# Thirty-two sample rows of a projection: a fifth split token tile, or fp32 products in four column tiles

**Trace summary.** How to read it: one execution, slowest core, us unless ns; L and a number is a source line. 1 busy time by engine, 2 the same in 40 slices (tenths; PEclk the granted TensorE clock), 3 DMA queues, 4 the chain that set the end, 5 groups by cost and what they waited for, 6 DMA issues and landing times.

```text
span 1801.4 us, 31891 instructions
## 1 busy us (share of the span) xinstructions
PE 1690.8 (94%) x13112; PEld 1549.3 (86%) x13112; DVE 791.4 (44%) x1298; ACT 697.3 (39%) x1330; POOL 450.5 (25%) x509
## 2 busy tenths in 40 slices
PE   4998997898999999999999889899989999999997
PEld 3887996697999999998999746578778999999996
DVE  4897315537322223245211378655645532223225
ACT  4885333425321232224223355455643431123212
POOL 0000232566100011244113211054536510011114
PEclk9999998999999999999999899979999999999998
DMA  7341622522233223322311755300022223332321
GB/s 249 141 167 47 201 93 78 184 68 88 76 94 94 70 93 94 86 79 94 110 52 47 189 210 210 118 1 2 2 49 72 92 83 84 90 94 74 89 70 50
DMA packets 149621, 174.90 MB, mean 97 GB/s; under 512 B 6332, under 2 KB 141768, under 8 KB 146664
## 3 DMA queue, kind: packets, MB, share of 16 engines
q1 hardware_dynamic: 138488, 112.19, 20.8%
q0 software_dynamic: 8800, 60.11, 9.3%
q10 hardware_dynamic: 2224, 1.05, 0.3%
HBM read 166.61 MB, written 15.05 MB: 101 GB/s over the span
## 4 chain that ended last, share of the span: by engine, by line
PE 83%; DVE 10%; ACT 3%; issue 1%; POOL 1%; DMA 1%; SPq 1%; ACTq 0%; DVEq 0%; POOLq 0%; PEldq 0%
PE ps L338 45%; PE ps L319 13%; PE ps L499 4%; PE ps L1020 4%; PE ps L1364 3%; PE ps L1373 2%; PE ps L1389 2%; DVE resid L616 2%; PE ps L976 2%; PE ps L2512 1%; PE ps L2464 1%; DVE w_lo L304 1%; DVE xc_lo L1005 1%; DVE rstd L465 1%; DVE x_lo L621 1%
## 5 line engine op out<-in xcount | busy, mean ns | idle before, releaser
L338 PE MATMUL ps<-x_hi,w_hi 128*128 128x272 f32 x1248 | 360.9, 289 | 12.2 <-DVEq L254 6.7
L338 PE MATMUL ps<-x_hi,w_lo 128*128 128x272 f32 x1248 | 359.8, 288 | 0.0
L338 PE MATMUL ps<-x_lo,w_hi 128*128 128x272 f32 x1248 | 359.2, 288 | 0.0
L304 DVE TENSOR_TENSOR w_lo<-w_raw,w_hi 128x2048 fp32r<-128x2048 f32 (+1 forms) x94 | 216.5, 2305 | 206.6 <-ACT w_hi L299 206.0
L338 PE MATMUL ps<-h_lo,w_hi 128*128 128x272 f32 x896 | 258.1, 288 | 0.0
L338 PE MATMUL ps<-h_hi,w_hi 128*128 128x272 f32 x896 | 257.8, 288 | 0.0
L338 PE MATMUL ps<-h_hi,w_lo 128*128 128x272 f32 x896 | 257.2, 287 | 0.0
L338 PEld LDWEIGHTS ps<-x_hi,w_hi 128*128 128x128 f32 x1248 | 236.1, 189 | 13.7 <-DVEq L254 7.1
L299 ACT ACTIVATE w_hi<-w_raw 128x2048 fp32r<-128x2048 f32 (+1 forms) x94 | 177.6, 1891 | 162.6 <-PE ps L338 159.2
L338 PEld LDWEIGHTS ps<-x_lo,w_hi 128*128 128x128 f32 x1248 | 236.3, 189 | 0.0
L338 PEld LDWEIGHTS ps<-x_hi,w_lo 128*128 128x128 f32 x1248 | 236.1, 189 | 0.0
(11 more groups left out here) (413 smaller groups left out, 3289.9 us busy)
## 6 DMA issues: line engine op xcount, KB each, us to landing
w_raw<-in_w_up SPq DMA_DIRECT2D x32, 1024.0 KB, 5.4
w_raw<-in_w_down SPq DMA_DIRECT2D x32, 1024.0 KB, 5.8
out_win_s<-in_cache_win_kv SPq DMA_DIRECT2D x8, 1016.0 KB, 14.8
w_raw<-in_w_in_a SPq DMA_DIRECT2D x7, 1024.0 KB, 5.2
w_raw<-in_w_kv_shared SPq DMA_DIRECT2D x6, 1024.0 KB, 5.1
arena<-in_cache_win_kv POOLq DMA_DIRECT2D x5, 1024.0 KB, 10.2
w_raw<-in_w_mem_kv SPq DMA_DIRECT2D x4, 1024.0 KB, 6.4
w_raw<-in_w_out_a SPq DMA_DIRECT2D x4, 1024.0 KB, 5.2
```

The lines of the kernel that those rows point to most:

```text
L304: nc.vector.tensor_tensor(w_lo[:, par, 0:n], w_raw[:, par, 0:n], w_hi[:, par, 0:n].bitcast(F32), ALU.subtract).then_inc(split_ready, 1)
L338: mm = nc.tensor.matmul(ps[:, bank + half, 0:HALF], lhsT, rhs, start=k == 0 and x == 0, stop=k == nk - 1 and x == 2)
```

**Old kernel.**

| | before |
|---|---|
| time, median of 3 runs | 1804.82 us (1801.37 to 1806.16) |
| the profiled execution's own time | 1803.43 us |
| its span in the profile | 1801.4 us |
| mean granted TensorE clock | 0.966 |
| TensorE matmul busy | 1690.8 us (94%), 13112 records |
| TensorE weight load busy | 1549.3 us (86%), 13112 records |
| VectorE / ScalarE / GpSimd busy | 791.4 / 697.3 / 450.5 us |
| TensorE's share of the chain that ended last | 83% |
| of it, the line of these token tiles (L319) | 13% |

**Task.**

```python
def shared_rows(h, pos, w_kv_shared):                 # 1024 x 1536: six slots of 256 columns
    kv = (h @ w_kv_shared).reshape(B, T, N_BRANCH, 2, NSA_KV_HEADS, HEAD_DIM)
    k = rope(kv[:, :, :, 0], pos)
    return jnp.stack([k, kv[:, :, :, 1]], axis=3)

def mixer_b(x, pos, mem_kv, attend, w_in, w_out):     # w_in 1024 x 1060: slots of 256, 256, 256, 146, 146
    proj = x @ w_in
    q = rope(proj[..., :NSA_WIDTH].reshape(B, T, NSA_HEADS, HEAD_DIM), pos)
    gates = jax.nn.sigmoid(proj[..., NSA_WIDTH:NSA_WIDTH + N_BRANCH * NSA_HEADS]...)
    q_mem = proj[..., NSA_WIDTH + N_BRANCH * NSA_HEADS:]...
    ...
```

**Modification.** From the third key/value slot on and in all five slots of the second input projection, the tile with the sample rows comes first in the slot and is made of fp32 matmuls of `x_hi + x_lo` (a new tile `x_samples`, kept in the space of `mean`) with the unsplit weights in `w_raw`. Each quarter of the slot's columns goes to its own 32 output partitions. ScalarE evicts the four quarters to the rows of the samples. A later slot's load into `w_raw` waits for that tile, and GpSimd clears the fifth tile's rows of the queries and gates.

```diff
             for s in range(s0, s0 + n):
                 if s >= 2:
                     sp.wait_ge(split_ready, s - 1)
+                if W_KV + 4 <= s < W_INB + 7:
+                    sp.wait_ge(tile_done, T_KV + 5 * (s - 2 - W_KV) + 1)
                 load_slot(sp, s, slots[s])
...
+        x_samples = region(mean, 0, KD, SAMP)
+
+        def quarters(width):
+            return [(g, c, min(c + -(-width // 4), width)) for g, c in enumerate(range(0, width, -(-width // 4)))]
+
+        def pe_samples_slot(pe, s, t, width):
+            pe.wait_ge(*out_of(t - 2))
+            raw = w_raw[:, s % 2, 0:KD * width].rearrange("p (k c) -> p k c", c=width)
+            for k in range(KD):
+                for g, c0, c1 in quarters(width):
+                    mm = nc.tensor.matmul(ps[SAMP * g:SAMP * g + SAMP, 2 * (t % 2), 0:c1 - c0], x_samples[:, k, :], raw[:, k, c0:c1],
+                                          start=k == 0, stop=k == KD - 1, skip_group_check=True)
+            mm.then_inc(tile_done, 1)
+
+        def pe_rows_slot(pe, s, t0, width):
+            pe.wait_ge(split_ready, s + 1)
+            pe_samples_slot(pe, s, t0, width)
+            pe_token_slot(pe, s, t0 + 1, NQT, x_tok(x_hi), x_tok(x_lo), width)
+
         def pe_stage3(pe):
             pe_kv_first(pe)
+            pe.wait_ge(x_whole, 1)
             for c in range(2, 6):
-                pe_token_slot(pe, W_KV + c, T_KV + 5 * c, 5, x_tok(x_hi), x_tok(x_lo), 256)
+                pe_rows_slot(pe, W_KV + c, T_KV + 5 * c, 256)
...
             for c in range(5):
-                pe_token_slot(pe, W_INB + c, T_INB + 5 * c, 5, x_tok(x_hi), x_tok(x_lo), IN_B[c][1])
+                pe_rows_slot(pe, W_INB + c, T_INB + 5 * c, IN_B[c][1])
...
+        def act_samples_slot(act, t, width, place):
+            act.wait_ge(tile_done, t + 1)
+            for g, c0, c1 in quarters(width):
+                ins = nc.scalar.activation(place(c0, c1), ps[SAMP * g:SAMP * g + SAMP, 2 * (t % 2), 0:c1 - c0], ACT.Copy)
+            ins.then_inc(read_act, 1)
...
         def dve_stage3(dve):
+            dve.wait_ge(ln_lo, half_no(1, 1) + KD)
+            nc.vector.tensor_tensor(x_samples, x3(x_hi)[:, :, SEQ:TOK].bitcast(F32), x3(x_lo)[:, :, SEQ:TOK].bitcast(F32),
+                                    ALU.add).then_inc(x_whole, 1)
...
         def pool_stage3(pool):
             nc.gpsimd.memset(q_bd[:, :, :, :], 0.0).then_inc(q_bd_clear, 1)
+            pool.wait_ge(tile_done, T_KV)
+            nc.gpsimd.memset(q_rows[:, NQT, :], 0.0).then_inc(rows_clear, 1)
+            nc.gpsimd.memset(gm[:, NQT, 0:36], 0.0).then_inc(rows_clear, 1)
```

More of the change, by code:

```diff
@@ L851, in sp_slots @@
                     sp.wait_ge(split_ready, s - 1)
+                if W_KV + 4 <= s < W_INB + 7:
+                    sp.wait_ge(tile_done, T_KV + 5 * (s - 2 - W_KV) + 1)
                 load_slot(sp, s, slots[s])
+        x_whole = sem("x_whole")
+        rows_clear = sem("rows_clear")
         small_in = sem("small_in")
@@ L2082, in act_stage3 @@
                     act.wait_ge(kv_out[0 if c == 2 else 1], 32)
-                for j in range(5):
-                    t = T_KV + 5 * c + j
+                rows = v_bank[:, :, c // 2 - 1, :] if c in (3, 5) else k_rows[:, {0: 0, 1: 1, 2: 0, 4: 1}[c], :, :]
+                act_samples_slot(act, T_KV + 5 * c, 256, lambda c0, c1: rows[0:SAMP, NQT, c0:c1])
+                for j in range(NQT):
+                    t = T_KV + 5 * c + 1 + j
                     act.wait_ge(tile_done, t + 1)
-                    dst = v_bank[:, j, c // 2 - 1, :] if c in (3, 5) else k_rows[:, {0: 0, 1: 1, 2: 0, 4: 1}[c], j, :]
-                    nc.scalar.activation(dst, ps[:, 2 * (t % 2), 0:256], ACT.Copy).then_inc(read_act, 1)
+                    nc.scalar.activation(rows[:, j, :], ps[:, 2 * (t % 2), 0:256], ACT.Copy).then_inc(read_act, 1)
                 if c == 3:
@@ L2092, in act_stage3 @@
                     act_split(act, W_INB + c + 1)
-                for j in range(5):
-                    t = T_INB + 5 * c + j
+                if c == 0:
+                    act.wait_ge(rows_clear, 2)
+                if c < 3:
+                    act_samples_slot(act, T_INB + 5 * c, 256, lambda c0, c1: q_rows[0:SAMP, NQT, q_place(4 * c + c0 // HD) * HD:
+                                                                                    (q_place(4 * c + c0 // HD) + 1) * HD])
+                else:
+                    act_samples_slot(act, T_INB + 5 * c, 146, lambda c0, c1: gm[0:SAMP, NQT, 146 * (c - 3) + c0:146 * (c - 3) + c1])
+                for j in range(NQT):
+                    t = T_INB + 5 * c + 1 + j
                     act.wait_ge(tile_done, t + 1)
```

**After the run.** The kernel now needs 0.87% less time.

| | before | after |
|---|---|---|
| time, median | 1803.09 us (4 runs, 1800.94 to 1806.16) | 1786.19 us (4 runs, 1784.84 to 1789.70) |
| ratio, 95% interval | | 0.9913 (0.9894 to 0.9933) |
| profiled execution: time / span | 1803.43 / 1801.4 us | 1787.34 / 1785.5 us |
| mean granted TensorE clock | 0.966 | 0.966 |
| TensorE matmul records | 13112 | 13472 |

A forecast was written before the change was run, and what follows sets the result against it. The prediction took TensorE's time per tile to bound the changed stretch: 25.4 us removed less 21.3 us added gives 4.1 us saved, a little more if narrow slots run faster, so about 1800.3 us, range 1793 to 1808.

The forecast's parts named there:

- TensorE sets the time here: In the changed projection slots: TensorE busy 14.00 of 14.00 us, so added evictions, memsets and VectorE's sum fall into idle time.
- The later weight loads don't matter: Loads into `w_raw`: a slot lasts some 14 us and a load lands about 5 us after issue, so no cost.
- Removed: Split fifth tiles dropped from the slots: seven at 2.86 us (256 columns), two at 2.67 us (146), saving 25.4 us.
- Added: Fp32 matmuls for the sample rows: nine times 32, two records each, 576 records at 37 ns (30 to 45), 21.3 us.
- The floor of about 1 ns per weight column: Record length in the added matmuls: weights set a minimum, read from 52 ns at four moving and 48 weight columns.
- The overlap is only partial there: Alternating column tiles, 64 weight and 128 moving columns: 78 ns per record, as a matmul's two records share a tile.
- The strongest way to slower: Sample-row matmuls: 32-wide column tiles don't overlap, 62 ns per record, 35.7 us added, about 1815 us; slower by over 0.3%: 0.14.

**Why the prediction was wrong.**

It foresaw the right direction and a quarter of the size: 4 us were forecast, and 16.9 us came. The time, 1786.19 us, fell below the range of 1793 to 1808. The step that failed is the price of the added matmuls, and behind it the assumption that the second record of a matmul holds up the next column tile.

The main cause of the outcome: the products of the 32 sample rows go to four column tiles of the array, neighbours in four different tiles, and the four streams run at once. So the tile of the sample rows (the samples tile) costs 1.22 us, where the fifth tile of three split products cost 2.85 us. With the same instructions all in one column tile the kernel took 1808.7 us, slower than before by a ratio of 1.0034, and a samples tile's records (64 of them, two for each fp32 matmul) took 3.69 us in place of 1.04.

- **TensorE sets the time here, and the evictions, memsets and the sum on VectorE are hidden.** Right. TensorE waits for nothing in the changed slots, and the stretch shrank by 15.4 us, of which its tiles lost 15.1.
- **The later weight loads don't matter.** Right. A load now waits for the samples tile of the slot two before, and no wait of TensorE came of it in the stretch.
- **Removed: seven tiles of 2.86 us and two of 2.67, 25.4 us.** Right: the four token tiles that are left in each slot still take 2.85 or 2.68 us each.
- **Added: 576 records at an estimated 37 ns, 21.3 us.** This is the term that failed. A record took 16 ns at 64 columns and 11 ns at 37, and the nine samples tiles, with the wider gaps at their ends, cost 7 x 1.22 + 2 x 0.86 = 10.3 us. Two readings made it too large.
  - *The floor of about 1 ns per weight column.* It was read off a group with four moving columns and 48 weight columns, at 52 ns a record, whose records all follow each other in one place of the array. A record with 32 weight columns takes 35 ns in one column tile, where 31 ns are its 37 columns' stream, and 11 ns when neighbours alternate over four. A cost seen without alternating tiles was taken over to alternating ones, where it isn't paid in turn.
  - *"The overlap is only partial there, since two records of one matmul share a tile."* It was read off the attention's value products: two column tiles, 64 weight columns, 128 moving ones, 78 ns a record. The two records of a matmul do follow one another in their tile, but the next tile doesn't wait for the second: in a slot of 146 columns the fourth tile's first record started when only three of the six records ahead of it in program order had. Had each tile waited for the second record of the one before, only neighbouring records would overlap, and a samples tile would take about 32 x 53 ns = 1.7 us, an estimate from the stream of 64 columns; it took 1.04. With two column tiles of 128 columns each the 32 records took 1.87 us, 58 ns each, which is one tile's stream (2 x 106 ns) and 22 ns for every four records; that time fits either order (16 x 106 ns = 1.7 us with waiting), so the four tiles and the starts decide. The value products show the same in the trace before: inside a group, records start in pairs 6 ns apart and the pairs 109 ns apart, 55 ns a record. Most of what 78 ns has above that lies at the ends of their groups of 4 to 16 records, some 150 ns a group. So the overlap of two tiles was whole there too, and two more tiles should have divided it again. It was scaled as a cost of a record instead.
- **The strongest way to slower: no overlap, 62 ns a record, 1815 us.** It did not come, since column tiles of 32 do overlap. As a price of the case without them it was fair: with one column tile a record took 58 ns (35 in narrow slots) and the kernel 1808.7 us.

The Trainium skill, TensorEngine Tiling (Array Packing), section Tiling Modes, states that different tiles load weights and multiply in parallel; the runs agree (1.04 us in four tiles, 1.87 in two, 3.57 to 3.69 in one). The same list says that a change of the tiling mode drains TensorE. That fits the edges of a samples tile, the wider gaps between starts at its two ends, 0.2 us in all per slot, though no run takes the drain apart: the edges are the same in every run with 32 weight columns, whether one, two or four tiles.

The Trainium skill, TensorE: Matmul & The Clock Gate, section Part 3: Packing small matmuls — row/col tiling, says that matmuls keep the program's order, and that only weight loads are pulled ahead. The trace here differs on the matmuls. With the four column tiles one after another the 64 records took 3.11 us in place of 1.04, so the order counts; but three records of the third tile started after the first record of the fourth, which stands behind them in the program, and at each change of tile 0.19 us were saved. With alternating tiles the fourth tile's first record overtook three.

What stays open: how far ahead of its turn a record of another tile can start (three records here), and what the 0.2 us at the edges of a samples tile are.

**What to carry to other kernels.**

A few rows left over (here 32 of 544) need not cost a full token tile: with the rows as a narrow stationary operand and the columns cut into as many parts as there are column tiles, a step lasts little longer than one part's stream (130 ns against 106 here), if the loop goes over the tiles innermost. When estimating it, take the stream of one tile per step, not a cost per record times the records. Read any overlapped group in the trace by how many tiles shared its time, before scaling it to more of them, and read the rate from starts inside the group: busy time over count mixes in its ends (78 ns where the rate was 55).

**What the runs showed of the hardware that was not expected.**

- Four column tiles cost little more than one of them: 130 ns per step for eight records of 64 columns, 106 ns being one tile's two. Eight weight loads of 32 columns hide in it.
- The order of the instructions alone is worth a factor of three: 3.11 us tile by tile, 1.04 us with tiles alternating, for the same 64 records.
- Fp32 matmuls do not start strictly in the program's order when they are in different column tiles: a record of the fourth tile started ahead of three records that stand before it, both with tiles alternating and, at the change of tile, with one tile after another.
- Fp32 at two records a matmul beats three split products here, but only in several tiles: with the same 32 useful rows the split tile took about 2.85 us at 256 columns and 2.68 us at 146 (24 matmuls of 0.119 and 0.112 us). At 256 columns the fp32 records took 3.57 to 3.69 us in one column tile, 1.04 in four. The split tile hardly shortens with the columns, while the samples tile shrank from 1.22 to 0.86 us. That its 24 weight changes set its time fits this, but no run takes it apart.
